# All projections of both mixers in three single passes over halves, a ring of four slots, and a new gather and scatter for the experts

**Profile.** How to read it: one execution, slowest core, us unless ns; L and a number is a source line. 1 busy time by engine, 2 the same in 40 slices (tenths; PEclk the granted TensorE clock), 3 DMA queues, 4 the chain that set the end, 5 groups by cost and what they waited for, 6 DMA issues and landing times.

```text
span 2114.7 us, 27908 instructions
## 1 busy us (share of the span) xinstructions
PE 1980.5 (94%) x10584; PEld 1657.1 (78%) x10584; DVE 1400.5 (66%) x1909; ACT 925.8 (44%) x917; POOL 187.4 (9%) x190
## 2 busy tenths in 40 slices
PE   4999999798999889999979789999999999999997
PEld 2986887675999789788767668888888788888885
DVE  3623897823755254499672449797979797979795
ACT  3521330222443153233021247575757575757573
POOL 1000672000000000077100000000000000000000
PEclk8999998798999999999789869999999999999998
DMA  8457435235555464643523339797979797979792
GB/s 325 160 182 294 162 124 167 98 135 204 199 180 177 174 246 160 239 139 122 165 85 120 119 121 369 288 367 289 369 288 365 284 356 300 367 291 367 291 364 82
DMA packets 69076, 482.70 MB, mean 228 GB/s; under 512 B 7808, under 2 KB 7808, under 8 KB 13120
## 3 DMA queue, kind: packets, MB, share of 16 engines
q1 hardware_dynamic: 63360, 458.76, 58.1%
q10 hardware_dynamic: 4896, 17.83, 2.6%
q0 software_dynamic: 672, 4.18, 0.7%
HBM read 468.00 MB, written 12.73 MB: 227 GB/s over the span
## 4 chain that ended last, share of the span: by engine, by line
PE 89%; DVE 4%; DMA 4%; ACT 2%; issue 1%; SPq 0%; DVEq 0%; ACTq 0%
PE bank L432 88%; DMA ring<-in_stream 3%; PE bank L757 1%; DVE big L1398 1%; ACT big L1017 0%; DVE ring_lo L1265 0%; DVE qkv L1485 0%; DVE h L1302 0%; DVE h L1304 0%; DVE big L1513 0%; DVE qkv L1483 0%; DVE tmp L1431 0%; DMA big<-in_state_h 0%; DVE tmp_r L1307 0%; ACT tmp L1021 0%
## 5 line engine op out<-in xcount | busy, mean ns | idle before, releaser
L1255 DVE TENSOR_TENSOR w_lo<-ring,w_hi 128x2048 fp32r<-128x2048 f32 x266 | 596.3, 2288 | 67.3 <-ACT w_hi L838 61.5
L838 ACT ACTIVATE w_hi<-ring 128x2048 fp32r<-128x2048 f32 x266 | 497.9, 1915 | 49.1 <-PE bank L432 49.1
L432 PE MATMUL bank<-h,ring 128*128 128x264 f32 x1280 | 317.7, 410 | 0.0
L432 PEld LDWEIGHTS bank<-h,ring 128*128 128x128 f32 x1280 | 256.4, 203 | 48.2 <-issue 2.0
L432 PE MATMUL bank<-w_hi,tok_hi 128*128 128x512 f32 x704 | 282.5, 401 | 2.1 <-issue 1.3
L432 PE MATMUL bank<-w_lo,tok_hi 128*128 128x512 f32 x704 | 276.6, 393 | 0.0
L432 PE MATMUL bank<-w_hi,tok_lo 128*128 128x512 f32 x704 | 276.0, 392 | 0.0
L432 PE MATMUL bank<-big_r 128*128 128x264 f32 x736 | 213.2, 290 | 18.9 <-DVE tmp_r L1307 11.3
L432 PE MATMUL bank<-big_r,ring_lo 128*128 128x264 f32 x736 | 211.4, 287 | 0.0
L1398 DVE SCALAR_TENSOR_TENSOR big<-ubuf,par,big 128x256 f32<-128x256 f32 x420 | 202.5, 557 | 3.5 <-DVE scratch L1229 3.4
L432 PE MATMUL bank<-tmp_r,big_r 128*128 128x264 f32 x560 | 161.6, 289 | 0.0
(11 more groups left out here) (248 smaller groups left out, 2770.5 us busy)
## 6 DMA issues: line engine op xcount, KB each, us to landing
ring<-in_moe SPq DMA_DIRECT2D x266, 1024.0 KB, 6.2
ring<-in_stream SPq DMA_DIRECT2D x169, 1024.0 KB, 4.9
big<-in_state_h ACTq DMA_DIRECT2D x16, 512.0 KB, 4.2
out_hs<-big ACTq DMA_DIRECT2D x16, 512.0 KB, 5.0
sconv<-in_state_c POOLq DMA_DIRECT2D x2, 960.0 KB, 7.5
out_cs<-big POOLq DMA_DIRECT2D x2, 960.0 KB, 6.2
x<-in_x SPq DMA_DIRECT2D x1, 1056.0 KB, 8.2
out_y<-h2tok SPq DMA_DIRECT2D x2, 528.0 KB, 2.7
```

Of the source, the lines that this page charges most:

```text
L432: return nc.tensor.matmul(out, lhsT, rhs, start=start, stop=stop)
L838: act.activation(w_hi[:, n % SPLIT_RING, :], ring[:, at % RING, :], ACT.Copy).then_inc(m_hi, 1)
L1255: dve.tensor_tensor(w_lo[:, n % SPLIT_RING, :], ring[:, at % RING, :], w_hi[:, n % SPLIT_RING, :].bitcast(fp32), ALU.subtract).then_inc(m_ ...
```

**Starting point.**

- median of 3 runs: 2121.03 us (2119.45 to 2129.46)
- the profiled execution: time, span: 2116.43 us, 2114.7 us
- busy share of the span: PE, DVE, ACT, POOL: 94%, 66%, 44%, 9%
- granted TensorE clock, share of full speed: 0.952
- gate tiles of layer 0: about 123 to 385 us
- ya, yb and wo of layer 0: about 402 to 501 us
- dense channel mixer: 532 to 725 us
- one expert: 105.7 us
- the DMA in the modulation from 511 to 532 us: 412 GB/s

**Task.**

```python
def trunk(x, c, s_hgrn, s_conv, P):          # x: 256 prompt tokens, and 8 sample tokens, D = 1024
    ...
    for l in range(DEPTH):                   # 2 layers
        mod = (c_act @ P['ada_w'][l] + P['ada_b'][l])[:, None, :]
        sh1, sc1, g1, sh2, sc2, g2 = jnp.split(mod, 6, axis=-1)
        h = rmsnorm(x, P['norm1_g'][l]) * (1 + sc1) + sh1
        z = h @ P['w_in'][l]
        zq, zf, zi, zg, za, zb, gate_a, gate_b = jnp.split(z, IN_SPLITS, axis=-1)
        ...
        o, s_out = gla_chunked(heads(q, HG_DK), heads(k, HG_DK), heads(zi.astype(f32), HG_DV),
                               heads(logf, HG_DK), s_hgrn[l].astype(f32))
        ...
        y_a = o @ P['w_hg_out'][l]
        u = za * jax.nn.sigmoid(zb)
        v, buf = causal_depthwise_conv(u, s_conv[l], P['conv_w'][l], P['conv_b'][l])
        v = jax.nn.silu(layernorm(v, P['conv_ln_g'][l], P['conv_ln_b'][l]))
        y_b = v @ P['w_conv_out'][l]
        mixed = jax.nn.sigmoid(gate_a) * y_a + jax.nn.sigmoid(gate_b) * y_b
        x = x + g1 * (mixed @ P['w_o'][l])
        h2 = rmsnorm(x, P['norm2_g'][l]) * (1 + sc2) + sh2
        j = l // 2
        if l % 2 == 0:
            f_out = swiglu(h2, P['ffn_w_gate'][j], P['ffn_w_up'][j], P['ffn_w_down'][j])
        else:
            f_out = moe_swiglu(h2, P['router_w'][j], P['moe_w_gate'][j], P['moe_w_up'][j],
                               P['moe_w_down'][j])      # top 2 of 8 experts
        x = x + g2 * f_out
    ...
```

**Modification.** The ring has 4 slots in the mixers and 6 in the experts. Every projection of the mixers is now split, in units of half a slot, which is one output tile: the high half goes to one of four buffers, each free when the tile four before it has been multiplied. ScalarE and VectorE split the tile three ahead before they read the present one, at fixed places of their programs. The inputs of ya, yb and wo are split too, each in two parts. Levels 1 to 7 multiply and copy the second half of each block's columns only. In the experts the gather always takes 128 rows of the third token tile, the selection matrix is transposed in a single pass without the router's weight, which is gathered as a column; ScalarE scales the expert's output by it and writes a high half, VectorE a low half, and the scatter takes two single passes. F, the gates and other buffers move.

```diff
-RING = 6
+RING = 4
+MOE_RING = 6
...
+        def split_item(i):
+            l = int(i >= item(1, 0))
+            if FFN_ITEM <= i < item(1, 0):
+                r = i - FFN_ITEM
+                n = FFN0 + r
+                return n, slice(0, SLOT_W), HI[r % HI_RING], ("slot", n - HI_RING) if r >= HI_RING else None
+            m = i - item(l, 0)
+            n, half = divmod(UNIT_AT[l, m], 2)
+            g, t = MIX_TILES[m - HI_UNITS] if m >= HI_UNITS else (None, None)
+            return n, slice(half * HALF_W, (half + 1) * HALF_W), unit_hi[:, m % HI_UNITS, :], \
+                ("use", (g, l, t)) if m >= HI_UNITS else None
...
+            def split_mm(out, hi_src, lo_src, start, stop):
+                at_half, w = divmod(at["block"], SLOT_BLOCKS // 2)
+                n, half = divmod(at_half, 2)
                 at["block"] += 1
-                if w == 0:
-                    pe.wait_ge(landed[n % RING], 16 * (n // RING + 1))
-                ins = mm(out, ring[:, n % RING, w * P:(w + 1) * P], rhs, start, stop)
-                if w == 0:
+                if at_half in AT_UNIT:
+                    i = item(*AT_UNIT[at_half])
+                    first, base = w == 0, half * (SLOT_BLOCKS // 2)
+                else:
+                    i = FFN_ITEM + n - FFN0
+                    first, base = w == 0 and half == 0, 0
+                _, _, high, _ = split_item(i)
+                if first:
+                    pe.wait_ge(s_split, i + 1)
+                b = half * (SLOT_BLOCKS // 2) + w
+                w_high, w_low = high[:, (b - base) * P:(b - base + 1) * P], ring_lo[:, n % RING, b * P:(b + 1) * P]
+                ins = mm(out, w_high, hi_src, start, False)
+                if b == 0:
                     ins.then_inc(started, 1)
...
+                mm(out, w_high, lo_src, False, False)
+                return mm(out, w_low, hi_src, False, stop)
+            def project(name, hi, lo, tiles=KT, ready=None):
                 ps = open_use(name)
                 for k in range(tiles):
-                    if tiles_ready is not None:
-                        pe.wait_ge(s_h, tiles_ready + k)
-                    ins = split_mm(ps[:, 0:T], ((0, hi[:, k, :]), (0, lo[:, k, :]), (1, hi[:, k, :])),
-                                   k == 0, k == tiles - 1)
+                    if ready is not None and (k == 0 or len(ready) > 2 and k == KT // 2):
+                        pe.wait_ge(ready[0], ready[1 + 2 * k // KT])
+                    ins = split_mm(ps[:, 0:T], hi[:, k, :], lo[:, k, :], k == 0, k == tiles - 1)
                 ins.then_inc(psum_full, 1)
...
+                width = P if n == 0 else P // 2
+                for b in range(ATT_BANKS[n]):
                     ps = open_use(("att", l, n, b))
-                    for s in range(4):
-                        hd, c = divmod(4 * b + s, NCH)
+                    for s in range(HC // ATT_BANKS[n]):
+                        hd, c = divmod(HC // ATT_BANKS[n] * b + s, NCH)
                         tok = slice(c * CH, (c + 1) * CH)
-                        a, w = (K, Q) if n == 0 else (as_kt(Xb[n % 2]), as_kt(Xb[n % 2]))
-                        ins = mm(ps[:, s * P:(s + 1) * P], a[:, hd, tok], w[:, hd, tok])
+                        if n == 0:
+                            pair = K[:, hd, tok], Q[:, hd, tok]
+                        else:
+                            both = as_kt(Xb[n % 2])[:, hd, tok]
+                            pair = both, second_half(both, n)
+                        ins = mm(ps[:, s * width:(s + 1) * width], *pair)
...
-                    project((g, l, t), h)
+                    project((g, l, t), H_HI, h_lo)
...
-                    project(("ya", l, t), V)
+                    project(("ya", l, t), K_R, Q_R, KT, (s_on, 2 * l + 1, 2 * l + 2) if t == 0 else None)
...
-                    project(("yb", l, t), SBZ)
-                pe.wait_ge(s_mix, l + 1)
+                    project(("yb", l, t), X0_R, X1_R, KT, (s_ybs, 2 * l + 1, 2 * l + 2) if t == 0 else None)
                 for t in range(KT):
-                    project(("wo", l, t), GA)
+                    project(("wo", l, t), K_R, Q_R, KT, (s_mixs, 2 * l + 1, 2 * l + 2) if t == 0 else None)
...
+                        for tt in range(3):
+                            ins = mm(ps[:, g * P:(g + 1) * P], H2TOK[:, tt, (k0 + g) * P:(k0 + g + 1) * P],
+                                     SEL[e][:, tt, :].bitcast(fp32), tt == 0, tt == 2)
                     ins.then_inc(psum_full, 1)
...
-                    ins = mm(ps[:, t0:t0 + tn], SELC[e][0:tn, tt, :], ident[0:tn, 0:tn])
+                    mm(ps[:, t0:t0 + tn], SEL[e][:, tt, :], ident_r[:, 0:tn])
+                for tt in range(3):
+                    ins = mm(ps[:, T:T + 1], SEL[e][:, tt, :].bitcast(fp32), CUR[:, 1, e, tt:tt + 1], tt == 0, tt == 2)
                 ins.then_inc(psum_full, 1)
...
-                    mm(ps[:, 0:T], YE[:, t * P:(t + 1) * P], SCT[s % 2][:, :]).then_inc(psum_full, 1)
+                    mm(ps[:, 0:T], YE_HI[:, t * P:(t + 1) * P], SCT[s % 2][:, :], True, False)
+                    mm(ps[:, 0:T], YE_LO[:, t * P:(t + 1) * P], SCT[s % 2][:, :], False, True).then_inc(psum_full, 1)
...
             def split_high(until):
-                while high[0] < len(SPLIT_SLOTS) and SPLIT_SLOTS[high[0]] < until:
-                    n = SPLIT_SLOTS[high[0]]
-                    buf, free = high_halves(n)
+                while high[0] < min(until, ITEMS):
+                    n, cols, buf, free = split_item(high[0])
                     act.wait_ge(landed[n % RING], 16 * (n // RING + 1))
-                    if free is not None:
-                        act.wait_ge(started, free)
-                    act.activation(buf, ring[:, n % RING, :], ACT.Copy).then_inc(s_high, 1)
+                    if free is not None and free[0] == "slot":
+                        act.wait_ge(started, free[1] + 2)
+                    elif free is not None:
+                        act.wait_ge(psum_full, USE[free[1]] + 1)
+                    act.activation(buf, ring[:, n % RING, cols], ACT.Copy).then_inc(s_high, 1)
                     high[0] += 1
...
+                    split_high(item(l, 3 * KT + r + HI_UNITS))
...
+                split_high(item(l, 72))
                 act.wait_ge(s_xc, l + 1)
                 act.activation(as_kt(DEC), SBZ, ACT.Square).then_inc(s_sq, 1)
                 inverse_root(("var", l), row[:, 1, :], s_rstd)
+                split_high(item(l, 74))
...
-                    act.activation(YE[:, half * 512:(half + 1) * 512], ps[:, :], ACT.Copy)\
-                        .then_inc(psum_read[(MOE_USE0 + down + half) % BANKS], 1)
+                    act.activation(YE_HI[:, half * 512:(half + 1) * 512], ps[:, :], ACT.Copy, scale=WCAP[s % 2][:, 0:1])\
+                        .then_inc(m_ye, 1)
...
+            def halves_of(src, hi, lo, k, signal):
+                link(dve.tensor_copy(hi[:, k, :], src[:, k, :]))
+                dve.tensor_tensor(lo[:, k, :], src[:, k, :], hi[:, k, :].bitcast(fp32), ALU.subtract).then_inc(signal, 1)
...
+                    for b in range(ATT_BANKS[n]):
                         name = ("att", l, n, b)
                         ps = await_use(dve, name)
-                        if n > 0:
-                            own_read(("att", l, n - 1, b))
-                        ins = dve.copy_predicated(attb[:, 4 * b:4 * b + 4, :], bc(masks[:, n, :], 1, [P, 4, P]),
-                                                  ps[:, :].rearrange("p (a n) -> p a n", a=4))
+                        if n == 0:
+                            ins = dve.copy_predicated(attb[:, 4 * b:4 * b + 4, :], bc(masks[:, n, :], 1, [P, 4, P]),
+                                                      ps[:, :].rearrange("p (a n) -> p a n", a=4))
+                        else:
+                            m = SPANS[n - 1]
+                            nb = P // (2 * m)
+                            out = attb[:, 8 * b:8 * b + 8, :].rearrange("p h (n a m) -> p h n a m", a=2, m=m)[:, :, :, 1, :]
+                            ins = dve.copy_predicated(out, bc(second_half(masks[:, n, :], n), 1, [P, 8, nb, m]),
+                                                      ps[:, :].rearrange("p (h n m) -> p h n m", h=8, m=m))
...
+                    split_low(item(l, 3 * KT + r + HI_UNITS))
...
+                    halves_of(V, K_R, Q_R, k, s_on)
...
+                    if t > MU_AFTER:
+                        split_low(item(l, 72 if t <= VAR_AFTER else 74))
...
+                for half in range(2):
+                    dve.wait_ge(s_yb, 2 * l + half + 1)
+                    halves_of(SBZ, X0_R, X1_R, slice(half * KT // 2, (half + 1) * KT // 2), s_ybs)
                 for t in range(KT):
                     name = ("yb", l, t)
+                    split_low(item(l, 76 + t))
...
+                        k = slice(t - 3, t + 1)
+                        link(dve.tensor_tensor(GA[:, k, :], GA[:, k, :], GB[:, k, :], ALU.add))
```

(121 more changed lines are left out.)

91 lines of the change are left out of this document (47 added, 44 removed).

**Forecast.** TensorE was taken to set the mixers' pace, with most of the cheaper blocks' gain not collected. Projections -40, late gate tiles +6, modulations +55 and experts -24 sum to -3; drained pipes and clock add 8: 2126 us, range 2088 to 2160.

**Effect.** The kernel now needs 2.4% more time.

| | before | after |
|---|---|---|
| median | 2120.24 us (2118.46 to 2129.46, 4 runs) | 2173.51 us (2168.94 to 2176.37, 4 runs) |
| span of the profiled execution | 2114.7 us | 2172.1 us |
| granted TensorE clock | 0.952 | 0.911 |

The ratio is 1.024, with a 95% interval of 1.0206 to 1.0275: the change made the kernel 53 us slower.

What follows compares the result with a forecast made beforehand.

Steps and rivals of the forecast that it cites:

- the credit for the cheaper projections: Mixers: 1024 plain float32 blocks become three passes over halves, at most 86 us saved, of which 40 us was credited.
- the two later projections and the early tiles keep about 20 us a layer with the narrow levels: Mixers, two later projections and early gate tiles: cheaper blocks and narrow levels together save 40 us in all.
- The gate tiles behind the last modulation: Late gate tiles: 18 us of added subtraction against VectorE's 20 us free, so no gain and 3 us lost per layer.
- 0.365 us a block: Mixers' TensorE: three passes over halves, as in the dense channel mixer, against 0.449 us for a plain float32 block.
- The modulations: Smaller ring and blocked ScalarE and VectorE: 14 us at each of three, 5 at two, 3 in dense mixer, +55 us.
- The experts: Each of 8 experts: scatter's 3.8 us halve, gather's short rows shed about 1 us; 3 us each, -24 us.
- The lower clock: Whole kernel: drained pipes, at a lower clock where TensorE idles, add some 8 us.
- The other side: Modulations: blocked engines catch up under TensorE's own tiles, costing 20 us instead of 55, ending at 2091 us; faster given 0.32.

**Why the prediction was wrong.**

The forecast was 2126 us, in a range of 2088 to 2160; the time was 2173.51 us, 53 us above before and outside the range. The mechanism at the modulations was the right one, its price too low; the credit for the cheaper projections was not there.

**The main cause, measured.** The smaller ring and the order in which the splits are asked for. With two slots less in the mixers' ring and nothing else changed, the kernel before took 2164.14 us, 43 more. With the splits no longer asked for across a modulation and nothing else changed, the changed kernel took 2140.32 us, 33 less. Together that is 76 us. The gate tiles behind the last modulation of each layer added 24 us (14.3 and 10.0), of which the smaller ring alone showed about 1 us in each. The router, the experts and the end gave back 46 us, so that 54 remain of the sum, where 53 were measured. The parts were measured in different kernels, so the sum is a check on them and does not show that they add.

**The step that failed: "the two later projections and the early tiles keep about 20 us a layer with the narrow levels", 40 us in all.** No row stood behind these 20 us, and they kept nothing. From the multiplication of the heads to the updated x, which holds ya, yb and wo, layer 0 took 104.5 instead of 105.1 us and layer 1 105.8 instead of 105.3. wo did fall, from 29.6 to 23.05 us for its 64 blocks, near what 0.365 us a block, the price in the dense mixer, promised; but ya rose from 45.0 to 52.6. Most of that, 4.7 us, lies between the start of the layer norm's mean and the end of its variance on TensorE, 19.2 us instead of 14.5: TensorE waits 4.1 us there for a split of ya's next tile, which VectorE does only when it has the mean. Another 1.6 us lie in ya's first half, which began at a granted clock of 0.50 for 9 us (before, at 0.63 for 4). It is not the convolution: with 38 us of it a layer left out on VectorE, ya still took 52.1 us, with the same wait of 4.1. No run moved the split alone. The price of 0.365 us a block is TensorE's; a tile costs 1.06 us on ScalarE and 1.24 on VectorE besides. What the early gate tiles and the narrow levels give was not measured apart either: the stretch between the two modulations of layer 0 took 45.3 us with the order mended, 49.4 in the kernel before with the smaller ring, and 43.7 in the kernel before as it was.

**The modulations: the mechanism right, the size too small.** I said that ScalarE and VectorE would block on a slot behind the modulation's eight, and that its row would queue up behind that, and estimated 14 us for each of three, 5 for each of two between the layers' parts and 3 in the dense mixer, 55 us. The three measured 17.1, 16.3 and 18.8 us, the other two and the dense mixer about 7, 8 and 5: some 73 us. Of the 55 us, 28 were for the ring, five modulations at 5 us and the dense mixer's 3; it cost 43 us by itself. There a modulation lost 5.8 to 9.0 us, the dense mixer 5.5, and the start 4.1, which was not in the sum. The order had 27 us and cost 33.

**The gate tiles behind the last modulation: no gain, as forecast, but a loss of 24 us instead of 6, and for another reason.** I argued from VectorE's free time, 20 us against 18 added, in the two last stretches before the heads. VectorE was indeed 95% busy after, but with 38 us of its convolution a layer left out, the stretch of layer 0, from the modulation at level 3 to the multiplication of the heads, fell by 0.6 us only (2167.53 us in all). GpSimd works the convolution of one of the eight tiles, ahead of a product for the sample tokens that TensorE waits for. These taps had grown from 60 to 72 us a layer (34.4 + 25.3 before, 44.4 + 27.2 after), and the product started 110.0 us behind that modulation instead of 99.6. With 22 us of GpSimd's work left out the stretch fell by 8 us, and with both by 13.5, to the length of before, the product again at 99.6 us. So two engines stood on the path, GpSimd first and VectorE close behind it; a sum of busy times on one engine did not show the other.

**The experts: right in kind, low in size.** The forecast had 24 us, 3 an expert, from half of the scatter and about 1 us of the gather. The scatter fell from 3.8 to 2.2 us, near the forecast; the gather fell from 8.4 to 5.5, not by 1. An expert's period fell by 4.65 us, and from the first silu to the end of the kernel that made 34.5 us. The 11.8 us up to the first silu I had not counted: 8.4 of them are the first gather, which went from 16.75 to 8.32 us in the chain of waits, at a granted clock of 0.50 before and 0.77 after, so that part of this gain is the clock's and not the gather's. These 22 us beyond the forecast hid part of the miss elsewhere.

**The lower clock.** The 8 us for drained pipes and a lower clock had no row behind them. The mean granted clock did fall, from 0.952 to 0.911; what that cost no run shows apart.

**The other side** that I named, that the blocked engines would catch up under TensorE's own tiles, did not happen: at the three modulations inside the gate tiles TensorE waited some 12 us each for the modulation's row, and 0.8 each with the order mended.

**What to carry to other kernels.**

An operation that runs ahead in an engine's program has to stop at whatever the consumer must pass first: a split that waited for a slot behind the modulation's eight held up work that was ready, and moving the split alone gave back 33 us. The smaller ring cost most where the stream of weights bunches, 5.8 to 9.0 us at each burst of eight slots; count a ring's depth at the burst, and try the smaller ring alone before anything is put in the space it frees. When an engine gets more work, ask which others it slows and who waits for them: here GpSimd, which had no work added, set the late stretch with VectorE close behind, and cutting VectorE's work alone gave 0.6 us. And where groups of passes alternate, read their time from the first start to the last end: the busy times of the two halves of the scatter add up to 4.1 us, and together they take 2.2.

**What the runs showed of the hardware.**

GpSimd's multiplication of a 128x256 tile took 1147 ns in the mean before, 1479 ns when VectorE also subtracted the gate tiles' halves, and 1212 ns when the gate tiles were no longer split, on VectorE or on ScalarE; the taps on GpSimd were the same. The Trainium skill, "SBUF — State Buffer", section "SBUF: two separate sides", says that VectorE and GpSimd share a pair of ports under an exclusive lock, which a VectorE operation with two SBUF inputs takes against a GpSimd operation that reads SBUF. The trace agrees in kind, since the added subtraction reads the slot and its high half from SBUF; the traces do not show the lock itself.

TensorE's granted clock was lower where the engine had been made to wait: from 135.4 to 185.0 us after, it was busy 32.51 of 49.6 us at a mean of 0.76, and the stretch behind it, to 245 us (busy 42.92 of 60 us), had 0.76 again, where before the stretch from 123 to 206 us (busy 77.11 of 83 us) had 0.96. It was also lower, 0.71, from 366.6 to 449.6 us after, where the trace shows the engine busy 72.86 of 83 us. What a level costs shows in the gather with its transposes: ahead of the first expert of the kernel before it took 16.75 us at 0.50 (1.2 GHz), in a later expert 9.3 us at 1.00 (2.4 GHz). How much of the 53 us is the clock's was not measured apart.

A pass over eight rows was no cheaper than one over 128: an expert's gather took 8.4 us before for 48 passes, 16 of them over eight rows, and 5.5 us after with all 48 over 128 rows, both at a granted clock of 1.00.
